# A hybrid decoder block on eight cores: token stages of 256 instead of 512, with a smaller ring of key and value slots

## The edit

W goes from 512 to 256, so a core has 8 stages of 2 tiles (TP = 2). Feature-major chunks, the tanh, gate, rotation and pooling instructions become half as wide and twice as many. The key and value buffers shrink from 9 blocks to a ring of 6 slots, with a function for the slot of a block. In `stage_b` the three remaining pooling groups, one per tile step before, are put into four slots of each tile's round in the order a1, b1, a2, b2, a3, b3, and the end of a group's pooling (`pfin`) now stands directly ahead of its `pool_b`. The final norm's square gets a scratch tile of its own instead of `sg0`.

```diff
-W = 512
+W = 256
 NS = T // W
+TP = W // 128
+RING = 3 * TP
...
-        kT = sb("kT", [128, 9 * 128], BF16)
-        vA = sb("vA", [128, 9, 2, 65], BF16)
+        kT = sb("kT", [128, RING * 128], BF16)
+        vA = sb("vA", [128, RING, 2, 65], BF16)
...
+        junkb = sb("junkb", [128, D], BF16)
...
+        def slot_of(gt):
+            if gt == 0:
+                return TP - 1
+            s_, t_ = divmod(gt - 1, TP)
+            return ((s_ + 1) * TP) % RING + t_
...
-            for t in range(4):
+            for t in range(TP):
                 norm_pe(t % 2, hi, t)
-                pn = sq(t + 2) if t + 2 < 4 else None
+                pn = sq(t + 2) if t + 2 < TP else None
...
+            state = {"pfin": None}
+
+            def mk_a(g):
+                def f():
+                    state["pfin"] = pool_a(s, g, hi)
+                return f
+
+            def mk_b(g):
+                def f():
+                    state["pfin"]()
+                    pool_b(g, hi, hi)
+                return f
+
+            items = []
+            for g in range(1, 4):
+                items += [mk_a(g), mk_b(g)]
+            slots = (1, 2, 3, 4) if TP == 2 else (2, 3)
+
+            def pool_slot(k):
+                if k in slots and items:
+                    items.pop(0)()
+
-            for t in range(4):
+            for t in range(TP):
...
+                pool_slot(1)
                 yield
                 att_scores(s, t, 1, 1 - p0)
-                if t > 0:
-                    pool_b(t, hi, hi)
-                yield ("qfree" if t == 3 else None)
+                pool_slot(2)
+                yield ("qfree" if t == TP - 1 else None)
                 oa = alloc2()
                 att_pv(s, t, 0, p0, oa)
-                pfin = pool_a(s, t + 1, hi) if t < 3 else None
+                pool_slot(3)
                 yield
                 att_pv(s, t, 1, 1 - p0, oa)
...
                 att_finish_dve(oa, 0, gi)
-                if pfin is not None:
-                    pfin()
+                pool_slot(4)
                 pend_fin = (hi, t, gi)
                 yield
+            while items:
+                items.pop(0)()
...
-            junk = sg0[:, :].bitcast(BF16)
+            junk = junkb[:, :]
...
-                i = rstd_of(ro[ri][:, :], [b_ro[ri]], junk, [b_sg0])
+                i = rstd_of(ro[ri][:, :], [b_ro[ri]], junk, [b_junk])
```

More of the change, by code:

```diff
@@ L183, in build_program @@
         b_xs = [B("xs0"), B("xs1")]
-        b_hT = [[B(f"hT{i}_{t}") for t in range(4)] for i in range(2)]
+        b_hT = [[B(f"hT{i}_{t}") for t in range(TP)] for i in range(2)]
         b_qT = [B(f"qT{c}") for c in range(4)]
-        b_kT = [B(f"kT{i}") for i in range(9)]
-        b_vA = [B(f"vA{i}") for i in range(9)]
+        b_kT = [B(f"kT{i}") for i in range(RING)]
+        b_vA = [B(f"vA{i}") for i in range(RING)]
+        def slot_of(gt):
[3 more added lines that the diff above has]
+            return ((s_ + 1) * TP) % RING + t_
         b_vones = B("vones")
@@ L191, in build_program @@
         b_go = [B("go0"), B("go1")]
-        b_goT = [[B(f"goT{i}_{t}") for t in range(4)] for i in range(2)]
+        b_goT = [[B(f"goT{i}_{t}") for t in range(TP)] for i in range(2)]
         b_pu, b_pA, b_pB, b_spz = B("pu"), B("pA"), B("pB"), B("spz")
@@ L201, in build_program @@
         b_den, b_rden = B("den"), B("rden")
+        b_junk = B("junk")
         b_bank = [B(f"bank{i}") for i in range(8)]
@@ L366, in v_part @@
         def v_part(gt, hi, t):
-            sl = gt % 9
+            sl = slot_of(gt)
             bv = alloc1()
@@ L394, in halo_proj @@
             bk = fm_chunk(C_K, "k", 1, 128)
-            rope_chunk(bk, 128, kT[:, 0:128], [b_kT[0]], (csh, snh, b_csh, b_snh), slot=1)
+            hs = slot_of(0)
+            rope_chunk(bk, 128, kT[:, hs * 128:(hs + 1) * 128], [b_kT[hs]], (csh, snh, b_csh, b_snh), slot=1)
             v_part(0, 1, 0)
@@ L409, in att_scores @@
         def att_scores(s, t, g, pti):
-            gt = 1 + 4 * s + t
+            gt = 1 + TP * s + t
             sb2 = alloc2()
@@ L414, in att_scores @@
             for kb in range(2):
-                sl = (gt - 1 + kb) % 9
+                sl = slot_of(gt - 1 + kb)
                 op("pe", lambda e, kb=kb, sl=sl: e.matmul(
@@ L474, in pool_a @@
             bk = fm_chunk(C_PU + g * 128, "pu", hi, W)
-            op("act", lambda e: e.activation(out=pu[:, 16:16 + W], in_=bank(bk), func=AF.Copy),
+            op("act", lambda e: e.activation(out=pu[:, 16:16 + W], in_=bank(bk, W), func=AF.Copy),
                reads=[b_bank[bk]], writes=[b_pu])
@@ L510, in pool_b @@
             bz = fm_chunk(C_PZ + g * 128, "pz", hi, W)
-            op("act", lambda e: e.activation(out=spz[:, :], in_=bank(bz), func=AF.Tanh, scale=0.5),
+            op("act", lambda e: e.activation(out=spz[:, :], in_=bank(bz, W), func=AF.Tanh, scale=0.5),
                reads=[b_bank[bz]], writes=[b_spz])
-            op("dve", lambda e: e.scalar_tensor_tensor(out=spz[:, :], in0=spz[:, :], scalar=1.0, in1=bank(bz),
+            op("dve", lambda e: e.scalar_tensor_tensor(out=spz[:, :], in0=spz[:, :], scalar=1.0, in1=bank(bz, W),
                                                        op0=ALU.add, op1=ALU.mult),
@@ L517, in pool_b @@
             bm = alloc1()
-            op("pe", lambda e: e.matmul(bank(bm), lhsT=pw[:, g, :], rhs=pooled[pi][:, :], start=True, stop=True),
+            op("pe", lambda e: e.matmul(bank(bm, W), lhsT=pw[:, g, :], rhs=pooled[pi][:, :], start=True, stop=True),
                reads=[b_w["pw"], b_pooled[pi]], writes=[b_bank[bm]])
-            op("dve", lambda e: e.scalar_tensor_tensor(out=gpT[gb][:, g, :], in0=bank(bm), scalar=psc[:, g:g + 1],
+            op("dve", lambda e: e.scalar_tensor_tensor(out=gpT[gb][:, g, :], in0=bank(bm, W), scalar=psc[:, g:g + 1],
                                                        in1=spz[:, :], op0=ALU.mult, op1=ALU.mult),
@@ L526, in stage_a1 @@
             hi = s % 2
-            gt0 = 1 + 4 * s
+            gt0 = 1 + TP * s
             load(cs[:, :], cos_d[:, 128 + s * W:128 + (s + 1) * W], [b_cs])
@@ L550, in stage_a1 @@
                 halo_proj()
-                for t in range(4):
+                for t in range(TP):
                     v_part(gt0 + t, hi, t)
                 yield
-            sl0 = gt0 % 9
+            sl0 = slot_of(gt0)
             bk = fm_chunk(C_K, "k", hi, W)
             yield
-            rope_chunk(bk, W, kT[:, sl0 * 128:sl0 * 128 + W], [b_kT[sl0 + i] for i in range(4)])
+            rope_chunk(bk, W, kT[:, sl0 * 128:sl0 * 128 + W], [b_kT[sl0 + i] for i in range(TP)])
             yield
@@ L620, in stage_m @@
                 b0 = fm_chunk(C_G0 + oc * 128, "g0", hi, W)
-                op("act", lambda e, b0=b0: e.activation(out=sg0[:, :], in_=bank(b0), func=AF.Tanh, scale=0.5),
+                op("act", lambda e, b0=b0: e.activation(out=sg0[:, :], in_=bank(b0, W), func=AF.Tanh, scale=0.5),
                    reads=[b_bank[b0]], writes=[b_sg0])
@@ L625, in stage_m @@
                 b1 = fm_chunk(C_G1 + oc * 128, "g1", hi, W)
-                op("act", lambda e, b1=b1: e.activation(out=sg1[:, :], in_=bank(b1), func=AF.Tanh, scale=0.5),
+                op("act", lambda e, b1=b1: e.activation(out=sg1[:, :], in_=bank(b1, W), func=AF.Tanh, scale=0.5),
                    reads=[b_bank[b1]], writes=[b_sg1])
@@ L631, in stage_m @@
                 for kc in range(4):
-                    op("pe", lambda e, kc=kc, bp=bp, oc=oc: e.matmul(bank(bp), lhsT=w_bp[:, kc, oc * 128:(oc + 1) * 128],
+                    op("pe", lambda e, kc=kc, bp=bp, oc=oc: e.matmul(bank(bp, W), lhsT=w_bp[:, kc, oc * 128:(oc + 1) * 128],
                                                               rhs=gpT[hi][:, kc, :], start=(kc == 0), stop=(kc == 3)),
@@ L636, in stage_m @@
                 for kc in range(4):
-                    op("pe", lambda e, kc=kc, ba=ba, oc=oc: e.matmul(bank(ba), lhsT=w_ba[:, kc, oc * 128:(oc + 1) * 128],
+                    op("pe", lambda e, kc=kc, ba=ba, oc=oc: e.matmul(bank(ba, W), lhsT=w_ba[:, kc, oc * 128:(oc + 1) * 128],
                                                               rhs=goT[hi][:, kc, :], start=(kc == 0), stop=(kc == 3)),
                        reads=[b_w["ba"]] + b_goT[hi], writes=[b_bank[ba]])
-                op("dve", lambda e, bp=bp: e.scalar_tensor_tensor(out=sg0[:, :], in0=sg0[:, :], scalar=1.0, in1=bank(bp),
+                op("dve", lambda e, bp=bp: e.scalar_tensor_tensor(out=sg0[:, :], in0=sg0[:, :], scalar=1.0, in1=bank(bp, W),
                                                                   op0=ALU.add, op1=ALU.mult),
@@ L643, in stage_m @@
                 rel(bp)
-                op("dve", lambda e, ba=ba: e.scalar_tensor_tensor(out=sg1[:, :], in0=sg1[:, :], scalar=1.0, in1=bank(ba),
+                op("dve", lambda e, ba=ba: e.scalar_tensor_tensor(out=sg1[:, :], in0=sg1[:, :], scalar=1.0, in1=bank(ba, W),
```

## What the kernel has to compute

```python
def reference(x, ...):                        # x (2, 8192, 1024) float32
    h = rms_norm(x, norm_gain)
    proj = h @ w_in                           # 1024 -> 4352 columns
    pool_u, pool_z, q, k, v, attn_z, gate_logits = split(proj)
    pooled = causal_multiscale_pool(pool_u)   # trailing means over 2/4/8/16 tokens, minus the token
    pooled = einsum('bsgc,gcd->bsgd', pooled, pool_w) * pool_scale
    pool_branch = (pooled * silu(pool_z)) @ w_branch_pool
    q, k = apply_rope(q), apply_rope(k)       # 8 query heads, 2 key/value heads of 64
    o = sliding_window_gqa_with_sinks(q, k, v, sinks)   # window 128, blocks of 128 queries
    attn_branch = (o * silu(attn_z)) @ w_branch_attn
    g = sigmoid(gate_logits)                  # two gates of 1024 channels
    merged = g[0] * pool_branch + g[1] * attn_branch
    return rms_norm(x + merged @ w_out, final_gain)
```

## The kernel as it stood

| what | value |
|---|---|
| time, median of 2 runs | 574.36 us (573.07 to 575.66) |
| profiled execution: its own time, and its span | 574.03 us, 572.5 us |
| busy: PE (TensorE matmul), PEld (weight load) | 439.2 us (77%), 201.9 us (35%) |
| busy: DVE (VectorE), ACT (ScalarE), POOL (GpSimd) | 230.9 us (40%), 178.4 us (31%), 164.2 us (29%) |
| chain of work that ended last | PE 60%, DMA 10%, DVE 9%, POOL 8%, issue 7%, ACT 4% |
| read from HBM, written | 46.97 MB, 8.39 MB |

### One profiled run, no edit

The page is one execution under the profiler, slowest core; times in us unless marked ns, Lnnn a source line. Parts: engine busy times, 40 slices in busy tenths (PEclk is TensorE's granted clock), DMA queues, the critical chain, the costliest instruction groups (busy, mean ns, idle before and its releaser), DMA issues.

```text
span 572.5 us, 7140 instructions; the slowest of 8 cores (567.7 to 572.5 us)
## 1 busy us (share of the span) xinstructions
PE 439.2 (77%) x2322; PEld 201.9 (35%) x2322; DVE 230.9 (40%) x330; ACT 178.4 (31%) x283; POOL 164.2 (29%) x223
## 2 busy tenths in 40 slices
PE   0118914697999988778899888697999969799860
PEld 0116302232444334343344344342444424344330
DVE  1112331445545454355455442453445424522242
ACT  2331243143236432422246333222332313222120
POOL 4110531133223341213424503134134141232111
PEclk9999965798999999999899999998999979899995
DMA  8993099990030400013404000033000001420022
GB/s 161 206 212 57 2 210 204 169 172 16 2 110 1 148 0 2 2 74 111 147 1 147 1 2 0 39 146 110 1 1 1 1 2 50 170 74 1 1 110 111
DMA packets 18773, 42.58 MB, mean 74 GB/s; under 512 B 1328, under 2 KB 7088, under 8 KB 18736
## 3 DMA queue, kind: packets, MB, share of 16 engines
q0 software_dynamic: 11824, 21.63, 18.9%
q1 hardware_dynamic: 6912, 20.49, 11.2%
HBM read 46.97 MB, written 8.39 MB: 97 GB/s over the span
## 4 chain that ended last, share of the span: by engine, by line
PE 60%; DMA 10%; DVE 9%; POOL 8%; issue 7%; ACT 4%; SPq 0%; DVEq 0%; POOLq 0%; ACTq 0%
PE ps L342 32%; DMA sb_xa<-x_c 7%; PE ps L675 6%; PE ps L632 4%; PE ps L637 4%; PE ps L381 3%; PE ps L356 3%; DVE sb_hT L330 3%; PE ps L416 2%; POOL sb_pB L488 2%; PE ps L370 2%; POOL sb_qT L363 1%; POOL sb_pA L482 1%; PE ps L436 1%; DVE sb_ro L685 1%
## 5 line engine op out<-in xcount | busy, mean ns | idle before, releaser
L342 PE MATMUL ps<-sb_hT,sb_w_in 128*128 128x512 bf16 (+1 forms) x968 | 225.8, 384 | 6.0 <-DVE sb_sg L640 3.4
L342 PEld LDWEIGHTS ps<-sb_hT,sb_w_in 128*128 128x128 bf16 x968 | 93.3, 101 | 119.3 <-issue 26.8
L648 POOL TENSOR_TENSOR sb_mT<-sb_sg 128x512 bf16<-128x512 f32 x32 | 41.8, 1305 | 150.7 <-DVE sb_sg L644 118.4
L675 PE MATMUL ps<-sb_w_out,sb_mT 128*128 128x512 bf16 x256 | 62.2, 393 | 9.7 <-POOL sb_mT L648 6.9
L327 PE MATMUL ps<-sb_idb,sb_xs 128*128 128x128 bf16 x136 | 13.2, 255 | 45.6 <-ACT sb_xs L317 45.6
L426 DVE TENSOR_TENSOR sb_PT<-sb_PT,sb_msk 128x1024 bf16<-128x1024 bf16 x32 | 23.6, 737 | 59.4 <-ACT sb_PT L420 59.4
L640 DVE SCALAR_TENSOR_TENSOR sb_sg<-sb_sg,ps 128x512 f32<-128x512 f32 x32 | 21.9, 685 | 53.3 <-PE ps L632 53.3
L621 ACT ACTIVATE sb_sg<-ps 128x512 f32<-128x512 f32 x32 | 19.1, 596 | 77.2 <-POOL sb_mT L648 47.6
L420 ACT ACTIVATE sb_PT<-ps 128x1024 bf16<-128x1024 f32 x32 | 32.7, 1021 | 24.3 <-PE ps L416 24.0
L303 POOL TENSOR_SCALAR sb_st<-sb_st 128x1 f32<-128x1 f32 x33 | 6.2, 189 | 116.4 <-ACT sb_sg L301 59.2
L675 PEld LDWEIGHTS ps<-sb_w_out,sb_mT 128*128 128x128 bf16 x256 | 25.0, 100 | 41.1 <-issue 16.5
(11 more groups left out here) (73 smaller groups left out, 478.9 us busy)
## 6 DMA issues: line engine op xcount, KB each, us to landing
sb_xa<-x_c SPq DMA_DIRECT2D x16, 512.0 KB, 6.6
sb_ro<-x_c SPq DMA_DIRECT2D x16, 512.0 KB, 3.3
out_c<-sb_ro POOLq DMA_DIRECT2D x16, 512.0 KB, 3.0
sb_w_in<-w_in_l POOLq DMA_DIRECT2D x4, 1024.0 KB, 32.5
sb_w_in<-w_in_l POOLq DMA_DIRECT2D x2, 2048.0 KB, 41.3
sb_w_out<-w_out_l POOLq DMA_DIRECT2D x1, 2048.0 KB, 57.8
sb_cs<-cosT SPq DMA_DIRECT2D x4, 256.0 KB, 4.8
sb_sn<-sinT SPq DMA_DIRECT2D x4, 256.0 KB, 5.3
```

The costliest lines, as they stand in the source:

```text
L342: op("pe", lambda e, kc=kc: e.matmul(bank(bk, n), lhsT=w_in[:, kc, c0:c0 + 128], rhs=hT[hi][:, kc, 0:n], start=(kc == 0), stop=(kc == 7)), ...
L648: op("pool", lambda e, oc=oc: e.tensor_tensor(out=mT[:, oc, :], in0=sg0[:, :], in1=sg1[:, :], op=ALU.add), reads=[b_sg0, b_sg1], writes=[b ...
L675: op("pe", lambda e, kc=kc, half=half, yb=yb, t=t: e.matmul(bank(yb + half), lhsT=mT[:, kc, t * 128:(t + 1) * 128], rhs=w_out[:, kc, half ...
```

## Forecast, written ahead of the run

TensorE was taken to bound the steady part but not the two ends, which the change halves. The sum: 574 - 16 (last output part) - 30 (fill) + 8 (instructions) + 15 (pooling waits) + 7 (part changes) = 558 us, range 536 to 582.

## Measured

Change in run time: +11.9%.

The change makes the kernel slower: 644.12 us against 575.83 us, both medians of the same comparison, a ratio of 1.1189 with a 95% interval of 1.1166 to 1.1212. The forecast was 558 us, range 536 to 582. The profiled execution took 645.81 us, with a span of 644.1 us on core 1. Some executions ran in a second, slower state: the ratios are of the fast ones alone, while a median time can include a slow one.

What follows compares the result with a forecast made beforehand.

Steps and rivals of the forecast that it cites:

- the pooling wait: At the matmul needing the pooling adds: about 1 us of wait at half of 24 places, up to 2 elsewhere; +15 us.
- The strongest way to the other side: Pooling chains stall TensorE 2 to 3 us at 24 places, weights gate the fill as before: about 590 us; slower by over 2%: 0.16.
- The term of the ends: Start and end of the kernel, where TensorE is not the bound, both halved: -30 us and -16 us.
- The fill: Kernel start, waiting on token tiles and weights: merge can begin at 90 to 95 us instead of 155, some -30 us.
- The last output part: Output part of the last stage alone: two tiles instead of four, 34 us become about 18, so -16.
- Twice as many parts and instructions: Whole kernel: twice as many changes of part +7 us, added matmul instructions +8 us.
- the +8: Pairs of 256-column matmuls replacing 512-column ones, 1,200 pairs: between 0 and +20 us, taken as +8.
- the base: Time of the kernel before the change from which the forecast's sum starts: 574 us.

## Afterwards

### Why the prediction was wrong

The main cause of the 68 us is the new order of the pooling parts. Each group's start, a chain through ScalarE, GpSimd and VectorE, now stands one step ahead of the TensorE matmul that needs its result, and TensorE runs its matmuls in the order in which they were emitted, so it stops there: 59.1 us of waits at that matmul, against 4.5 us before. With the same half-width stages and only the pooling parts spread over three steps the ratio to the kernel before fell from 1.119 to 1.034, so the order is worth 49 us; with the matmul's operand exchanged for one that is ready long before it was 1.035; and with the new order in the kernel of 512 and no other change the ratio was 1.061, 35 us slower. Three runs from different sides agree that the order costs time, and the two at half width agree on how much.

- **The step that failed: the pooling wait, +15 us in the sum, 49 us in fact.** The prediction saw the wait coming and mis-sized it: it set the pooling adds alone, 4.9 us for the widest group at 512, against some 2 us of TensorE work, put a group's start two steps ahead of its matmul, and expected about 1 us of wait at half of the 24 places and up to 2 us at the rest. The start stands one step ahead. The work in between was nearly 3 us in the place that was read; the chain was what it had too short, 5.5 us from ScalarE's copy to the matmul: 3.3 us for the adds and 2.2 us for the copies ahead of them, the end of the pooling on VectorE and the hand-overs. Nor did the adds halve: the four adds of the widest group took 0.65, 0.64, 0.64 and 0.99 us, 2.9 us in all, against 4.5 us at 512. So the waits of one stage were 1.53, 2.46 and 2.96 us, and about 2.5 us a place on average (59.1 over 24). At the first of the three places the end of the pooling also stood in VectorE's queue behind the mask of the scores; at the other two VectorE had stood idle for 0.57 and 0.69 us when the last add ended. The sum took the low side of its own words, too: 12 places at 1 us and 12 at 2, less the 4.5 us lost before, make 31.5 us.
- **The direction.** Forecast 558 us, faster; measured 644 us, slower by 11.9%. The strongest way to the other side, priced at 590 us, was that the pooling chains stall TensorE 2 to 3 us at each of 24 places and that the weights hold up the start of the kernel as long as before. The first half of it came, the second did not. Its price did not follow from its terms either: 574 - 16 + 8 + 7, with 48 to 72 us of stalls less the 4.5 us of before, is some 617 to 640 us.
- **The cost behind the waits, left out of the sum.** After the third wait the granted clock fell to its lower level: eight matmuls of 256 columns took 1.71 us instead of 0.87 to 0.89, and the attention and merge part ran at a mean granted clock of 0.87 where it had 1.00 before. TensorE's busy time rose from 439.2 to 472.7 us, and was 454.3 us with the pooling spread.
- **The term of the ends, overdrawn: -46 us in the sum, about -24 in fact.** The fill was to give 30 us (62 us less time, less 33 us of TensorE work that moves behind it) and the last output part 16. By that reckoning the fill held: with the pooling spread the first matmul of the attention gate of stage 1 starts at 93.7 us instead of 158.4, 64.7 us earlier, with 35.8 us less of TensorE work done by then (50.0 instead of 85.8), which gives 29. The last output part did get shorter (20.5 instead of 34.0 us), but 7 us of TensorE work in it only moved ahead, and the 16 us left that out. Both left out that the moved work runs at the pace of the steady part and not at TensorE's busy time. From the first gate matmul of the last stage to the end, the kernel with the pooling spread takes 79.0 us less (94.8 instead of 173.8), and between the two gate matmuls 163.9 us more, where six cycles of 67.4 us (a cycle is an attention and merge part and the norm and output part behind it) stand in place of two of 120.1 us. Had a half-width cycle taken half, 60.1 us, the ends would have been worth 64.7 + 79.0 - 120.1, that is about 24 us.
- **Twice as many parts and instructions: +7 and +8 in the sum, some 44 us in fact.** Even with the pooling spread, six cycles of 67.4 us instead of 60.1 lose 44 us; the stage that was cut open loses 4.2 us in the attention and merge part (41.3 against 37.1) and 2.4 us in the norm and output part (25.2 against 22.8). Less the 24 us of the ends this is the 20 us that the change costs without the new order.
- **The matmuls are the small part of that.** Eight matmuls of 256 take 0.87 to 0.89 us and of 512 took 1.73 us, so two narrow ones cost up to 3% more than one wide one, an estimated 1.5 to 7.5 us for 1,200 pairs: the +8 was at the upper end. The Trainium skill, "TensorE: Matmul & The Clock Gate", section "Wait — 56ns, not 53.3ns?", gives a warm matmul its columns at 2.4 GHz and about 2.5 ns more, which would be an estimated 109 ns for 256 columns; the trace agrees, 0.87 us for eight being 0.109 each.

With the measured sizes the prediction's own sum closes: 576 - 24 + 44 + 49 = 645 us (the 24 and the 44 split one measured 20 us). Of the 86 us by which the forecast missed, 34 are the pooling wait, 29 the cost of the narrower parts and 22 the ends; about 2 are the base, 576 instead of 574.

What was not confirmed on the way: that more TensorE work between a group's start and its matmul shortens the wait. With twice the merge work in each round beside the new order the waits stayed (60.6 us) and the kernel became slower, 673.6 us. In the place that was read, the merge's own tanh and add and the scores' exponential and mask stood in the same queues ahead of the end of the pooling. TensorE work that brings nothing into those queues was not tried.

What stays open is how the 44 us divide. One part can be located: over the whole run TensorE waits 24.3 us for the copy ahead of the rotation of Q and K with the pooling spread, 24.0 us in the changed kernel and 10.6 us before. In the stage that was cut open, all waits at the rotation and at the projection behind it are 4.2 us against 1.9 as half of the part before, and so nearly all of the 2.4 us lost in the norm and output part. That they cause the loss is read from the trace, and no run tested it. Starting the next stage's norm two merge blocks later, beside the spread pooling, moved waits from the transposes of the attention output and the pooling matmul to the merge's gate projections (3.1 us there became 18.1) and left the time where it was within the intervals (ratio 1.030 against 1.034). The work that goes by tiles of 128 tokens, such as that norm (two squares, a wait and two copies, about 5 us on ScalarE), did not become shorter, and a merge block beside it takes 2.6 instead of 5.2 us; that this is the larger share is argued from the traces and not shown. The smaller ring of key and value slots and the scratch tile of the final norm were not tested alone; no wait of TensorE is put down to them.

### What to carry to other kernels

When a part is moved closer to its consumer, follow its result through every engine that it passes, and count the whole chain, with copies and hand-overs, and what is emitted ahead of it in each queue: here adds of 3.3 us became a chain of 5.5, and TensorE paid for it at each of 24 places. Price the way to the other side with the same terms as the forecast. A shorter last part is only worth what it does not push into the parts ahead. Halving a stage shortens the ends (24 us here), but each stage then has half as much work to cover the waits that do not halve (44 us here, the division of which is open).

### What the runs showed of the hardware

Waits of 1.5 to 3 us, three in some 20 us, were followed by the lower clock: TensorE was granted 0.54 from 344 to 352 us and 1.00 again from 356 us, here from the windows of the changed kernel (the last three columns are the granted clock, the share of the DMA engines and what they moved).

```profile
core 1: us, PE busy (x) PEld busy (x) DVE busy (x) ACT busy (x) POOL busy (x), PEclk, DMA share, GB/s
...
344.00:352.00 8.00, 5.22 (x38) 3.79 (x39) 3.68 (x8) 4.54 (x8) 3.06 (x6) 0.54 0.00 0
352.00:356.00 4.00, 4.00 (x26) 3.04 (x24) 0.84 (x2) 0.98 (x2) 0.72 (x1) 0.64 0.02 4
356.00:367.30 11.30, 11.30 (x106) 10.13 (x104) 3.52 (x9) 3.40 (x9) 2.89 (x4) 1.00 0.00 1
```

At half the width an instruction took more than half of the time: the gate products on VectorE 420 ns at 256 columns against 685 at 512, the merge's add on GpSimd 723 against 1,305, the tanh on ScalarE 382 against 597. A straight line through the two widths puts the fixed part at an estimated 155, 141 and 167 ns.
